# A one-core decoder step: matmuls split in two halves of 288 columns, the S5 input kept by time step, and one wait moved

### What does this kernel compute?

```python
h = _adanorm(x, p['norm_mix'], shift1, scale1)
proj = jnp.einsum('btd,de->bte', h, p['w_in'])
q_raw, f_raw, i_raw, g_raw, u = jnp.split(proj, [D_HGRN, 2 * D_HGRN, 3 * D_HGRN, 4 * D_HGRN], axis=-1)
...
o_h, s_h_new = _hgrn2_recurrence(q, heads(1.0 - f), heads(i_raw), heads(jnp.log(f)), s_h.astype(f32))
...
_, _, xs_re, xs_im = lax.associative_scan(_complex_affine_combine, (a_re, a_im, bu_re, bu_im), axis=1)
y = (jnp.einsum('btgp,ghp->btgh', xs_re, p['ssm_c_re']) - jnp.einsum('btgp,ghp->btgh', xs_im, p['ssm_c_im'])
     + p['ssm_d'] * ug)
y = jax.nn.gelu(y).reshape(bsz, t, D_SSM)
y = y * jax.nn.sigmoid(jnp.dot(y, p['ssm_w_glu']) + p['ssm_b_glu'])
y = _rms(y) * p['ssm_norm']
```

### What was edited?

The token columns of a `proj_cols` unit, of the gating product and of the sum of squares go as two matmuls of 288 columns into the two banks, in place of 512 and 64 (`both(b)` names the two halves); their evictions on ACT and DVE become one instruction over both banks. `uT` holds u as (t c), the four time steps one after the other: ACT's copy of a u unit writes it so, scattering neighbouring columns 144 elements apart. So `u_steps(r)` now gives neighbouring elements. Y is copied by ACT into a scratch row `ybl`, still by time step, the gelu runs there, and its last multiplication on DVE writes `uT` back in (c t) order, four elements apart. On PE, the waits for `s5_finout` and `s5_Yout` leave their place ahead of the first conditioning piece: `s5_Yout` now stands behind unit 17 and `s5_finout` behind unit 18.

```diff
         def u_steps(r):
-            return uT[:, r, :].rearrange("p (c t) -> p t c", t=L)
+            return uT[:, r, :].rearrange("p (t c) -> p t c", t=L)
+        def both(b):
+            return banks[:, 512 * b:512 * (b + 2)].rearrange("p (k n) -> p k n", k=2)[:, :, 0:HALF]
...
@@ ACT, proj_cols @@
-                act.activation(dst[:, 0:TP], b0[:, :], fn)
-                ins = act.activation(dst[:, TP:NT], b1[:, 0:NS], fn)
+                if unit < 4:
+                    ins = act.copy(uT[:, unit, :].rearrange("p (t k c) -> p k c t", t=L, k=2),
+                                   z.rearrange("p k (c t) -> p k c t", t=L))
+                else:
+                    dst = (fT, qT)[unit // 4 - 1][:, unit % 4]
+                    ins = act.activation(dst.rearrange("p (k n) -> p k n", k=2), z, ACT.Sigmoid)
...
@@ ACT, after Xb @@
-                    act.copy(u_steps(r)[:, 2 * hf:2 * hf + 2, :], ps[6 + hf][:, 0:2 * NC].rearrange("p (t c) -> p t c", t=2))\
-                       .then_inc(S["s5_Yout"], 1)
+                    act.copy(at(YB_ + HALF * hf, HALF), ps[6 + hf][:, 0:HALF]).then_inc(S["s5_Yout"], 1)
...
@@ DVE, end of the gelu; its three other steps read ybl in place of y @@
-                    link(tt(y, y, at(tq[1], NT), ALU.mult))
+                y = uT[:, r, :].rearrange("p (c t) -> p t c", t=L)
+                ins = tt(y, ybl.rearrange("p (t c) -> p t c", t=L), at(tq[1], NT).rearrange("p (t c) -> p t c", t=L), ALU.mult)
...
@@ PE, proj_cols; the gating product and the sum of squares alike @@
-                    mm(b0[:, :], lhs, hT[:, c, 0:TP], c == 0, c == KC - 1)
-                    ins = mm(b1[:, 0:NS], lhs, hT[:, c, TP:NT], c == 0, c == KC - 1)
+                    for k in range(2):
+                        ins = mm(z[:, k, :], lhs, hT[:, c, HALF * k:HALF * (k + 1)], c == 0, c == KC - 1)
...
@@ PE, after the S5 loop @@
-            pe.wait_ge(S["s5_finout"], 2)
-            pe.wait_ge(S["s5_Yout"], 2 * SF)
             for h in range(H):
                 if h == 0:
                     pe.wait_ge(S["proj_act"], 17)
                 ada_piece(2, h)
-                for unit in ((17, 18), (19,), (20,), (21,))[h]:
+                if h == 0:
+                    proj_rows(17)
+                    pe.wait_ge(S["s5_Yout"], 2 * SF)
+                for unit in ((18,), (19,), (20,), (21,))[h]:
                     proj_rows(unit)
+                if h == 0:
+                    pe.wait_ge(S["s5_finout"], 2)
                 pe.wait_ge(S["hprep"], h + 1)
```

More of the change, by code:

```diff
@@ L347, in unit_banks @@
                 b = 4 + unit % 4
-            return ps[b], ps[b ^ 1]
+            return b
         @block.sync
@@ L638, in proj_cols @@
             def proj_cols(unit):
-                b0, b1 = unit_banks(unit)
+                z = both(unit_banks(unit))
                 act.wait_ge(S["proj_mm"], unit + 1)
-                dst = (uT, fT, qT)[unit // 4][:, unit % 4]
-                fn = ACT.Copy if unit < 4 else ACT.Sigmoid
-                act.activation(dst[:, 0:TP], b0[:, :], fn)
-                ins = act.activation(dst[:, TP:NT], b1[:, 0:NS], fn)
+                if unit < 4:
[4 more added lines that the diff above has]
+                    ins = act.activation(dst.rearrange("p (k n) -> p k n", k=2), z, ACT.Sigmoid)
                 if unit >= 8:
@@ L647, in proj_cols @@
                         act.wait_ge(S["q_ready"], unit - 8)
-                    act.activation(qraw[:, 0:TP], b0[:, :], ACT.Copy, scale=float(P) ** -0.5)
-                    ins = act.activation(qraw[:, TP:NT], b1[:, 0:NS], ACT.Copy, scale=float(P) ** -0.5)
+                    ins = act.activation(qraw.rearrange("p (k n) -> p k n", k=2), z, ACT.Copy, scale=float(P) ** -0.5)
                 ins.then_inc(S["proj_act"], 1)
@@ L798, in _ @@
                 act.wait_ge(S["glu_mm"], m + 1)
-                act.activation(y2[:, m, 0:TP], ps[2 + 2 * (m % 2)][:, :], ACT.Sigmoid, bias=prm[:, 8 + m:9 + m])
-                act.activation(y2[:, m, TP:NT], ps[3 + 2 * (m % 2)][:, 0:NS], ACT.Sigmoid, bias=prm[:, 8 + m:9 + m])\
-                   .then_inc(S["glu_sig"], 1)
+                act.activation(y2[:, m, :].rearrange("p (k n) -> p k n", k=2), both(2 + 2 * (m % 2)), ACT.Sigmoid,
+                               bias=prm[:, 8 + m:9 + m]).then_inc(S["glu_sig"], 1)
             act.wait_ge(S["glu_rt"], 1)
@@ L1817, in _ @@
                     lhs = w[:, c, m * P:(m + 1) * P]
-                    mm(ps[2 + 2 * (m % 2)][:, :], lhs, uT[:, c, 0:TP], c == 0, c == SF - 1)
-                    ins = mm(ps[3 + 2 * (m % 2)][:, 0:NS], lhs, uT[:, c, TP:NT], c == 0, c == SF - 1)
+                    for k in range(2):
+                        ins = mm(both(2 + 2 * (m % 2))[:, k, :], lhs, uT[:, c, HALF * k:HALF * (k + 1)], c == 0, c == SF - 1)
                 ins.then_inc(S["glu_mm"], 1)
@@ L1835, in _ @@
                 pe.wait_ge(S["glu_sq"], m + 1)
-                mm(ps[6][:, :], ones, sqy[:, m, 0:TP], m == 0, m == SF - 1)
-                ins = mm(ps[7][:, 0:NS], ones, sqy[:, m, TP:NT], m == 0, m == SF - 1)
+                for k in range(2):
+                    ins = mm(both(6)[:, k, :], ones, sqy[:, m, HALF * k:HALF * (k + 1)], m == 0, m == SF - 1)
             ins.then_inc(S["glu_ss"], 1)
```

21 lines of the change are left out of this document (12 added, 9 removed).

### What did one profiled run look like?

The page is one execution under the profiler, slowest core; times in us unless marked ns, Lnnn a source line. Parts: engine busy times, 40 slices in busy tenths (PEclk is TensorE's granted clock), DMA queues, the critical chain, the costliest instruction groups (busy, mean ns, idle before and its releaser), DMA issues.

```text
span 861.8 us, 8606 instructions
## 1 busy us (share of the span) xinstructions
PE 689.3 (80%) x3330; PEld 339.8 (39%) x3330; DVE 348.0 (40%) x869; ACT 163.8 (19%) x358; POOL 59.7 (7%) x96
## 2 busy tenths in 40 slices
PE   3579899999997989986799986698877786788700
PEld 2145555655443437763444433333322232223200
DVE  2279635254665753545245345211111111112277
ACT  2330201212125641120211012011110011001011
POOL 4000000110000020000000000200011001100000
PEclk9769999999998996997799997599999899999955
DMA  8970202020077039531884126469999999999362
GB/s 256 398 285 1 98 1 98 1 98 1 1 284 308 0 129 374 182 111 49 300 335 139 50 86 211 115 246 402 413 413 402 410 397 411 403 408 389 159 220 110
DMA packets 53402, 187.32 MB, mean 217 GB/s; under 512 B 7839, under 2 KB 12819, under 8 KB 45646
## 3 DMA queue, kind: packets, MB, share of 16 engines
q1 hardware_dynamic: 36614, 156.82, 47.0%
q10 hardware_dynamic: 10968, 18.72, 6.5%
q0 software_dynamic: 5776, 11.19, 4.1%
HBM read 176.83 MB, written 17.21 MB: 225 GB/s over the span
## 4 chain that ended last, share of the span: by engine, by line
PE 57%; DMA 19%; DVE 12%; SPq 6%; issue 2%; ACT 2%; ACTq 1%; DVEq 0%; POOLq 0%
PE ps L1528 54%; DMA sb<-in_moe_w_up 14%; DVE sb L917 7%; SPq L366 5%; DMA sb<-in_w_ada 2%; PE ps L1595 2%; DMA sb<-in_ssm_b_im 1%; DVE sb L1521 1%; DMA sb<-y_rows 1%; DVE sb L1231 1%; ACT sb L765 1%; DMA sb<-h_rows,sb 0%; DMA y_rows<-sb 0%; DVE sb L1257 0%; ACTq L559 0%
## 5 line engine op out<-in xcount | busy, mean ns | idle before, releaser
L1528 PE MATMUL ps<-sb 128*64 128x512 f32 (+12 forms) x2946 | 637.6, 504 | 92.0 <-DMA sb<-in_moe_w_up 47.4
L1528 PEld LDWEIGHTS ps<-sb 128*64 128x64 f32 (+6 forms) x2946 | 293.1, 162 | 400.6 <-issue 316.6
L917 DVE TENSOR_TENSOR sb<-sb 128x32 f32<-128x32 f32 (+16 forms) x391 | 172.3, 484 | 84.1 <-PE ps L1528 38.3
L917 DVE TENSOR_TENSOR sb<-ps,sb 128x256 f32<-128x256 f32 (+6 forms) x69 | 28.9, 440 | 222.8 <-ACT sb L869 182.2
L1595 PE MATMUL ps<-sb 128*128 128x128 f32 (+1 forms) x208 | 31.6, 303 | 9.2 <-DMA sb<-h_rows,sb 5.1
L869 ACT ACTIVATE sb<-ps 128x256 f32<-128x256 f32 x16 | 6.1, 384 | 170.3 <-PE ps L1528 170.3
L1595 PEld LDWEIGHTS ps<-sb 128*128 128x128 f32 (+1 forms) x208 | 27.2, 197 | 27.2 <-issue 17.6
L917 DVE TENSOR_TENSOR sb<-sb,ps 128x512 f32<-128x512 f32 (+1 forms) x40 | 17.8, 487 | 38.1 <-PE ps L1528 37.9
L543 POOL DMA_INDIRECT y_rows<-sb x16 | 16.2, 1014 | 231.6 <-DVE sb L1505 231.6
L1505 DVE TENSOR_SCALAR sb<-ps,sb 128x512 f32<-128x512 f32 x16 | 12.0, 751 | 45.0 <-PE ps L1528 45.0
L643 ACT ACTIVATE sb<-ps 128x512 f32<-128x512 f32 x12 | 7.2, 597 | 101.3 <-PE ps L1528 101.3
(11 more groups left out here) (221 smaller groups left out, 277.9 us busy)
## 6 DMA issues: line engine op xcount, KB each, us to landing
sb<-in_moe_w_gate SPq DMA_DIRECT2D x64, 512.0 KB, 13.6
sb<-in_moe_w_up SPq DMA_DIRECT2D x64, 512.0 KB, 15.7
sb<-in_moe_w_down SPq DMA_DIRECT2D x32, 1024.0 KB, 10.8
sb<-in_w_ada SPq DMA_DIRECT2D x12, 2048.0 KB, 9.2
sb<-in_w_in SPq DMA_DIRECT2D x5, 2048.0 KB, 19.3
sb<-in_w_ada_final SPq DMA_DIRECT2D x4, 2048.0 KB, 17.1
sb<-in_w_out SPq DMA_DIRECT2D x2, 2048.0 KB, 9.1
sb<-in_x_prompt SPq DMA_DIRECT2D x4, 512.0 KB, 9.3
```

The costliest lines, as they stand in the source:

```text
L917: return dve.tensor_tensor(out, x0, x1, op)
L1528: return pe.matmul(out, lhsT, rhs, start=start, stop=stop, skip_group_check=True)
```

### How fast was the old version?

| | us |
|---|---|
| median of 3 runs | 865.67 (865.55 to 867.8) |
| the profiled execution | 864.49 |
| its span in the trace | 861.8 |

### What was expected?

PE was taken as the bound from the u units through the S5 loop and gating. Terms 3.4 + 6.6 + 2.4 + 8.4 + 7.8 + 3.6 - 2.0 = 30.2 us gave 835.5 us as median; range 828 to 846, about 0.8.

### Faster or slower?

Run time went down by 3.5%.

The changed kernel takes 834.56 us (median of 4 runs, 833.92 to 836.95) where the kernel before, on the same chip, takes 865.61 (4 runs, 862.36 to 867.8): a ratio of the means of 0.9649, 95% interval 0.9613 to 0.9686. That is 31.05 us less; 835.5 us had been predicted. The profiled execution took 833.92 us with a span of 832.2.

A forecast was written before the change was run, and what follows sets the result against it.

The forecast's parts named there:

- nothing saved earlier is given back there: Experts' stream behind the router: it starts when the router is done and moves forward as a whole, keeping earlier savings.
- u units, 3.4 us: u units 0 to 3: halves of 288 columns save 3.8 us, less 0.4 for ACT's spaced copy.
- Units 5 to 11, 6.6 us: Projection units beside turns 0 and 1 of the S5 loop: seven units saving 0.94 us each with halves.
- W, 8.4 us: W in four S5 turns: neighbouring columns take it from 4.3 to 2.2 us, 2.1 saved a turn.
- the question that the prediction left at 0.13: Rival on W in the S5 loop: weight loads still bind it, 0.9 saved a turn, 840 us; chance 0.13.
- Kd, 7.8 us: Kd in S5 turns 0 to 2: neighbouring columns save 2.6 us a turn, from 5.0 to 2.4; nothing in turn 3.
- another engine takes over: Rival inside the S5 loop: half of its 22.8 us gain goes to another engine, 847 us; chance 0.07.
- The whole loop: S5 loop: a gain of 22.8 us, to show in the profile as about 23 us shorter.
- Gating, 2.4 us: Gating product and sum of squares: 16 + 4 pairs in halves, on a PE without gaps, save 2.4 us.
- The moved waits, 3.6 us: Behind the last Xb: transposes of Kh come 19.3 us after Xb's end for 22.9, 3.6 us sooner.
- The clock, 2.0 us lost: PE's half clock behind new idle times ahead of Xb and the transposes: 2.0 us lost, ends 0 and 3.9.
- The slower rival: Rival in the 288-column passes: each waits for its weight load, 48 us more on the path, about 905 us; chance 0.02.

### Why was the prediction right?

The sum was right within a microsecond, and most of its terms were, each in the place it was given. That it came out so close is in part luck. Matched matmul by matmul in the two profiled executions, the changed kernel is ahead by 0.6 us at the first u unit, 4.9 at K, 28.9 at the last Xb, 32.2 at the transposes of Kh, 30.1 at the gating product, 32.2 at the router, 31.6 at the last expert, and 29.9 at PE's last matmul. The terms without the clock had been put at 32.2 us and make 31.1 as measured below. The clock, put at a loss of 2.0, comes to a loss of about 2.2 over these two executions, but in other places than had been named. With the 0.6 us at the start, a microsecond in the loop that no row explains and 0.5 lost in the experts' stream, this makes the 29.9 to within 0.1.

- **What bounds the kernel.** PE, as predicted. Not all that came sooner stayed sooner: 2.2 us of the lead go in the recurrence and 1.7 at the last expert, both by the clock. In the recurrence the same 36 matmuls stand behind 1.78 us of idle time in the kernel before and behind 1.77 in the changed kernel (second fence, where the granted clock from 352.20 to 359.30 is 0.77), and cost 1.6 us more; eight matmuls ahead of them took 1.66 us for 1.17. In the experts' stream "nothing saved earlier is given back there" held within 1.5 us: from the router to the last expert the lead falls by 0.5 us here and by 1.4 in the changed kernel's second execution, and grows by 0.7 with the waits put back.

```profile
383.83 5.62 PE L1528 MATMUL ps<-sb 128*64 128x128 f32 x36 [1.78 <-DVE sb L1261]
```

```profile
352.16 7.22 PE L1535 MATMUL ps<-sb 128*64 128x128 f32 x36 [1.77 <-DVE sb L1268]
```

- **u units, 3.4 us.** The u units began at 55.26 in the kernel before (first row, PE's timeline) and K at 105.57, 50.31 us; now these are 100.64 - 54.64 = 46.00, so 4.3. Only 2.9 of them are the edit's: four units at the 0.84 us that unit 4 gained, less 0.45 for the copy of u with its columns apart (second fence, ACT's timeline of the changed kernel), which took 1.15 us for the 1.1 that was worked out. Some 1.3 are the clock, and luck: the four units took 33.00 us for 37.69, which is 1.3 more than four times 0.84. The kernel before still ran its u units at half clock 5.4 us behind their start, the changed kernel was at full clock 4.0 us behind it (last two fences, stretches with columns as in the earlier trace rows, before and after).

```profile
55.26 37.69 PE L1528 MATMUL ps<-sb 128*128 128x512 f32 x128 [1.77 <-DVE sb L917]
```

```profile
87.68 1.15 ACT L649 COPY sb<-ps 128x576 f32<-128x576 f32 x1 [6.60 <-PE ps L1535]
```

```profile
55.26:60.66 5.40, 5.40 (x10) 2.82 (x11) 5.12 (x36) 0.00 (x0) 0.00 (x0) 0.50 0.73 267
```

```profile
58.64:61.64 3.00, 3.00 (x14) 2.37 (x13) 2.80 (x28) 0.00 (x0) 0.00 (x0) 1.00 0.02 9
```

- **Units 5 to 11, 6.6 us.** Unit 4 gives 0.84 us, not 0.94, so 5.9. What a unit saves was worked out from the pace of the 512-column matmuls, and halves run a little above that.
- **W, 8.4 us.** 2.05 a turn, 8.2. The run with the order of u alone settles the question that the prediction left at 0.13: W was not bound by its weight loads, which were busy for 3.4 of 4.3 us, but by the step of its columns.
- **Kd, 7.8 us.** Twelve loads in 2.48 us for a predicted 2.4; from 5.0 that is 2.5 a turn. In the last turn it bought nothing, as predicted: the idle time ahead of Xb is 2.74 us for a predicted 2.6. Between 110 and 229 us PE waits for no other engine, so the cover that was named for turns 0 to 2 held, and "another engine takes over" did not happen.
- **The whole loop**, from K's first matmul to ACT's Y copy behind the last Xb, took 262.87 - 105.57 = 157.3 us and takes 235.12 - 100.64 = 134.5: 22.8 less, or 24.0 without the 1.1 that the lower clock now costs at Xb; 22.8 had been predicted. The terms as measured make 5.9 + 8.2 + 7.5 = 21.6. A part of the rest is a stretch at half clock that the kernel before had behind K's idle time and the changed kernel has not, though this idle time grew; that is 1.4 us the prediction did not count. For one more microsecond I have no row.
- **Gating, 2.4 us.** 51.49 - 49.36 = 2.1.
- **The moved waits, 3.6 us.** The transposes come 22.93 - 18.45 = 4.5 us sooner behind Xb in these two executions. The step that was off is Kh's time: 19.3 us was worked out, 18.45 measured. ACT's four DMA issues, which had been taken as they were, last 1.82 us (239.47 to 241.29) where they lasted 2.78 (267.70 to 270.48), and the logarithms and DVE's scan follow them. The run with the order of u alone, whose waits stand in their old place, has 1.81 us too, so 0.9 of the 4.5 us are not the moved waits' doing; why an issue got shorter no run shows. ACT's timeline of the kernel before:

```profile
267.70 0.38 ACTq L708 DMA_DIRECT2D out_ssm_re_sample<-sb  x1
...
269.61 0.87 ACTq L710 DMA_DIRECT2D out_ssm_im_prompt<-sb  x1
```

  In the time of the whole program the two runs with only the waits changed find 2.1 and 1.4 us; neither excludes 3.6.
- **The clock, 2.0 us lost.** This step named the wrong places. It lost 1.1 at Xb in this execution. At the transposes it lost nothing (in the run with 448 and 128 columns it did: the 32 matmuls behind them took 10.62 us for 8.97). In the u units and at K it gained 1.3 and 1.4; in the recurrence and at the last expert, where the prediction did not ask for it, it lost 2.1 and 1.7. That this makes 2.2, near the 2.0, is chance. The windows (columns as in the earlier trace rows) show the two stretches behind idle times, the first behind 2.46 us and at full clock, the second, Xb, behind 2.74 us and at half:

```profile
100.60:104.00 3.40, 3.35 (x28) 2.58 (x29) 1.38 (x9) 1.03 (x4) 0.00 (x0) 1.00 0.00 0
...
232.60:236.00 3.40, 3.40 (x48) 2.35 (x40) 0.08 (x1) 0.70 (x2) 0.00 (x0) 0.50 1.02 424
```

- **The slower rival** (a weight load cannot lie beside a pass) would have shown as units of 12 us. The 288-column passes run at 8.00 us a unit with a load each, on all 128 rows. The Trainium skill, TensorE: Matmul & The Clock Gate, "Part 3: Packing small matmuls", in its list of what overlaps, allows this only for other row groups. The trace does not agree with that list.
- **The parts together.** Alone, the halves and the order of u measured 13.7 and 17.8 us by the medians, the waits 2.1 by the ratio: 33.6 for 31.05 together. Each of these carries an interval of about 2 us, so they add up within what can be measured. Nothing shows that one part needs another.

The Trainium skill, Advanced Engine Details and Errata, "SBUF Cachelines", names lines of 16 bytes and a penalty when each access falls on another line; four float32 columns apart is one access to a line. The rows agree in direction, and give the price here: 0.50 us for a Kd pass of 288 columns apart, and 2.25 us for 4.3 in W. Only neighbours and four apart were run, so at which distance the price begins is not shown.

### What carries over to other kernels?

When PE is the bound, look at the pace of its passes, not at its busy share, which stays at 100% while each pair of matmuls waits for weights or each column for its place: compare one shape with the next, as W with Xb here. Split an odd width so that no pass is shorter than the distance of two full weight loads (about 0.11 us here, 128 columns); with longer passes the split made no difference that these runs could tell. Lay an operand that PE reads several times in the order in which it is read, and pay for the spacing once, in a copy on an engine that has time.

### What was not expected of the hardware?

- The lower clock does not follow from the idle time ahead of it. Behind the same 2.73 to 2.74 us ahead of the last Xb, PE ran at half clock in the changed kernel (3.31 us for Xb) and at full clock in the run with the order of u alone and in the one with the memset moved (2.17 each). Ahead of K, 2.06 us was followed by half clock in the kernel before, and 2.46 us was not in the changed one, while the run with the halves alone had 2.47 us of idle time and then half clock:

```profile
103.50:106.80 3.30, 3.30 (x8) 2.30 (x8) 0.00 (x0) 0.00 (x0) 0.00 (x0) 0.50 0.00 0
```

  In the recurrence 1.78 and 1.77 us were followed by different clocks too, and at the last expert 1.97 and 1.23 us. What decides it these runs don't show. A single profiled execution is thus worth no more than 1 to 2 us on such a term, and an idle time of PE should be given both prices.
- ACT's copy of 576 columns to places 144 elements apart takes 1.15 us; the plain copy of the same 576 columns, in ACT's timeline of the run with the halves alone, takes 0.64:

```profile
88.09 0.64 ACT L649 COPY sb<-ps 128x576 f32<-128x576 f32 x1 [7.12 <-PE ps L1535]
```
